# Delta heads: the order of scan round and inversion hop on TensorE in even steps

### What is the reference?

```python
def gated_delta_chunked(q, k, v, g, beta, s0):
    ...
    lower = jnp.where(strict, jnp.einsum('bnhik,bnhjk->bnhij', kb, kc) * decay, 0.0)
    a_mat = lower + jnp.eye(CHUNK, dtype=lower.dtype)
    rhs = jnp.concatenate([vc * bc[..., None], kb * jnp.exp(gc)[..., None]], axis=-1)
    sol = lax.linalg.triangular_solve(a_mat, rhs, left_side=True, lower=True, unit_diagonal=True)
    u, w = sol[..., :dv], sol[..., dv:]
    ...
    def step(s, xs):
        qg_i, kd_i, u_i, w_i, attn_i, gl_i = xs
        v_new = u_i - jnp.einsum('bhck,bhkv->bhcv', w_i, s)
        o = jnp.einsum('bhck,bhkv->bhcv', qg_i, s) + jnp.einsum('bhij,bhjv->bhiv', attn_i, v_new)
        s = s * jnp.exp(gl_i)[..., None, None] + jnp.einsum('bhck,bhcv->bhkv', kd_i, v_new)
        return s, o
```

### What does the change do?

In `pe_mix` the block of the scan moves behind the block of the hop, unaltered. In odd steps there is no hop, so nothing changes there. The programs of the other engines, the waits and the semaphores stay as they are.

```diff
@@ def pe_mix, for n, for u:
                 pe_gates(e, n, u)
-                m, r = n - 1, u % 3
-                if 0 <= m < NG:
-                    ...
-                    if r == 0:
-                        e.wait_ge(sem('sab'), G + 1)
-                        ...
-                    elif r == 1:
-                        ...
-                        e.wait_ge(sem('xb'), G + 1)
-                        e.matmul(PS['s'][:, 0:128], TTB[m % 2][:, G % 4, :], XB[p][:], start=True, stop=True).then_inc(sem('tx'), 1)
-                    else:
-                        ...
-                        e.wait_ge(sem('vns'), G + 1)
-                        ...
                 m, k = n, u // 2 + 1
                 if 0 <= m < NG and u % 2 == 0:
                     ...
                     ins.then_inc(sem('pm'), 1)
                 elif n < 0:
                     pe_ada(e, n, u)
+                m, r = n - 1, u % 3
+                if 0 <= m < NG:
+                    ...
+                    (the same block, unaltered)
                 pe_item(e, T)
                 pe_fill(e, T)
```

More of the change, by code:

```diff
@@ L1099, in pe_mix @@
                 pe_gates(e, n, u)
-                m, r = n - 1, u % 3
-                if 0 <= m < NG:
[L1102 to L1105, removed]
-                    if r == 0:
-                        e.wait_ge(sem('sab'), G + 1)
[L1108 to L1117, removed]
-                    elif r == 1:
-                        e.wait_ge(sem('re'), 5 * m + 5)
-                        e.wait_ge(sem('xb'), G + 1)
-                        e.matmul(PS['s'][:, 0:128], TTB[m % 2][:, G % 4, :], XB[p][:], start=True, stop=True).then_inc(sem('tx'), 1)
-                    else:
-                        if G >= 1:
-                            e.wait_ge(sem('oo'), G)
-                        e.wait_ge(sem('vns'), G + 1)
[L1126 to L1130, removed]
                 m, k = n, u // 2 + 1
@@ L1171, in pe_mix @@
                     pe_ada(e, n, u)
+                m, r = n - 1, u % 3
+                if 0 <= m < NG:
+                    G, h = 4 * m + u // 3, m // 4
+                    s = G % 16
+                    p, zy = G % 2, s in (0, 4)
+                    x, yc = xchunk(s), ychunk(s)
+                    if r == 0:
+                        e.wait_ge(sem('sab'), G + 1)
+                        if G >= 1:
+                            e.wait_ge(sem('vn'), G)
+                            e.wait_ge(sem('oq'), oqc(G - 1))
+                        ins = e.matmul(PS['s'][:, 0:128], kz(h, x), SAb[p][:, 0, :], start=True, stop=zy)
+                        if not zy:
+                            e.matmul(PS['s'][:, 0:128], kz(h, yc), SAb[p][:, 1, :], start=False, stop=True)
+                            if s >= 8:
+                                e.matmul(PS['s'][:, 128:256], KQZ[h % 2][:, x - 8, 128:256], SAb[p][:, 0, :], start=True, stop=False)
+                            ins = e.matmul(PS['s'][:, 128:256], KQZ[h % 2][:, yc - 8, 128:256], SAb[p][:, 1, :], start=s < 8, stop=True)
+                        ins.then_inc(sem('ks'), 1)
+                    elif r == 1:
+                        e.wait_ge(sem('re'), 5 * m + 5)
+                        e.wait_ge(sem('xb'), G + 1)
+                        e.matmul(PS['s'][:, 0:128], TTB[m % 2][:, G % 4, :], XB[p][:], start=True, stop=True).then_inc(sem('tx'), 1)
+                    else:
+                        if G >= 1:
+                            e.wait_ge(sem('oo'), G)
+                        e.wait_ge(sem('vns'), G + 1)
+                        e.matmul(PS['g'][:, 0:128], KTZ[h % 2][:, x, :], VNS[p][:], start=True, stop=True)
+                        e.matmul(PS['g'][:, 128:256], KTZ[h % 2][:, yc, :], VNS[p][:], start=True, stop=True)
+                        e.wait_ge(sem('vn'), G + 1)
+                        tfree(e, ('gm', m, 0))
+                        e.matmul(PS['g'][:, 256:384], ATT[m % 3][:, G % 4, :], VN[p][:], start=True, stop=True).then_inc(sem('av'), 1)
                 pe_item(e, T)
```

### Where does the old version spend its time?

How to read it: one execution, slowest core, us unless ns; L and a number is a source line. 1 busy time by engine, 2 the same in 40 slices (tenths; PEclk the granted TensorE clock), 3 DMA queues, 4 the chain that set the end, 5 groups by cost and what they waited for, 6 DMA issues and landing times.

```text
span 2185.2 us, 37731 instructions; the slowest of 8 cores (2166.7 to 2185.2 us)
## 1 busy us (share of the span) xinstructions
PE 1758.4 (80%) x12356; PEld 1090.3 (50%) x12356; DVE 995.3 (46%) x2401; ACT 687.0 (31%) x1535; POOL 564.8 (26%) x814
## 2 busy tenths in 40 slices
PE   2217788888788888898788658968999999999982
PEld 0114565666556555664343314535666656666541
DVE  1516566676666767564666782372222210000024
ACT  1214455463545546443343331253111110000000
POOL 0122456454545545451000000230101011010111
PEclk9558879798897979898788658979999999999996
DMA  9896845554554555222332306878565698655896
GB/s 252 132 169 100 138 78 99 90 95 77 91 93 81 84 93 99 45 52 52 46 64 38 55 13 176 138 150 166 98 105 98 106 149 163 103 98 99 132 171 186
DMA packets 93480, 233.54 MB, mean 107 GB/s; under 512 B 9584, under 2 KB 46704, under 8 KB 93296
## 3 DMA queue, kind: packets, MB, share of 16 engines
q0 software_dynamic: 47808, 173.63, 49.0%
q1 hardware_dynamic: 45488, 57.51, 9.2%
HBM read 385.62 MB, written 19.08 MB: 185 GB/s over the span
## 4 chain that ended last, share of the span: by engine, by line
PE 62%; DVE 13%; DMA 9%; issue 8%; POOL 3%; ACT 2%; SPq 1%; DVEq 0%; another core or an unknown queue 0%; POOLq 0%; ACTq 0%
PE ps_f L1001 14%; PE ps_j L1941 5%; PE ps_j L1962 5%; PE ps_f L1941 4%; PE ps_i L1152 4%; DMA wb<-w_ada 4%; PE ps_f L1962 4%; PE ps_j L1167 4%; PE ps_i L1941 2%; PE ps_g L1962 2%; PE ps_g L1941 2%; DMA wb<-w 2%; PE ps_i L1962 2%; DMA x<-xT 2%; PE ps_f L1923 1%
## 5 line engine op out<-in xcount | busy, mean ns | idle before, releaser
L1001 PE MATMUL ps_f<-hT,wb 128*128 128x512 bf16 (+1 forms) x2240 | 495.8, 364 | 12.0 <-DVE yk L1652 9.2
L1001 PEld LDWEIGHTS ps_f<-hT,wb 128*128 128x128 bf16 x2240 | 215.3, 105 | 162.7 <-issue 53.3
L453 POOL DMA_DIRECT2D wb<-w x156 | 82.8, 531 | 612.9 <-PE ps_j L1941 106.1
L2074 DVE TENSOR_TENSOR rt<-rl 128x384 bf16<-128x384 f32 x128 | 71.4, 558 | 251.3 <-ACT rl L2009 251.3
L1268 ACT ACTIVATE qq<-ps_i 128x512 fp32r<-128x512 f32 x160 | 95.6, 598 | 211.8 <-PE ps_i L1152 211.4
L1602 DVE CAST pr<-ps_j 128x512 fp32r<-128x512 f32 x128 | 88.3, 690 | 98.6 <-PE ps_j L1167 98.4
L1941 PE MATMUL ps_j<-h,wb 128*128 128x384 bf16 x688 | 117.6, 329 | 7.5 <-ACT h L2003 6.9
L1962 PE MATMUL ps_j<-rt,wb 128*128 128x384 bf16 x704 | 120.9, 326 | 3.0 <-DMA wb<-w 3.0
L874 POOL TENSOR_TENSOR sdc<-sr,egh 128x256 f32<-128x256 f32 x112 | 71.0, 634 | 201.7 <-DVE sr L1585 195.1
L1980 ACT ACTIVATE sqt<-ft 128x384 bf16<-128x384 f32 x32 | 16.7, 523 | 336.8 <-DVE ft L2045 336.8
L1941 PE MATMUL ps_f<-h,wb 128*128 128x384 bf16 x672 | 112.8, 326 | 0.0
(11 more groups left out here) (382 smaller groups left out, 3451.8 us busy)
## 6 DMA issues: line engine op xcount, KB each, us to landing
wb<-w POOLq DMA_DIRECT2D x156, 512.0 KB, 5.3
wb<-w_ada POOLq DMA_DIRECT2D x96, 512.0 KB, 7.4
wb<-w_in POOLq DMA_DIRECT2D x56, 512.0 KB, 6.1
bc<-scr_rows SPq DMA_DIRECT2D x64, 192.0 KB, 5.1
wb<-w_out POOLq DMA_DIRECT2D x22, 512.0 KB, 7.5
x<-xT SPq DMA_DIRECT2D x4, 2560.0 KB, 40.5
x<-xT SPq DMA_DIRECT2D x4, 1536.0 KB, 20.7
x_d<-x SPq DMA_DIRECT2D x2, 3072.0 KB, 19.9
```

The source lines that it names most:

```text
L453: e.dma_start(wb(i)[:].rearrange("p k n -> p (k n)"), wsrc[key[0]][key[1]]).then_inc(sem('w%d' % (i % NR)), 16)
L1001: ins = e.matmul(PS[bank][:, 0:wd], wb(i)[:, kc, :], hT[:, kc, c0:c0 + wd], start=kc == 0, stop=kc == 15)
L2074: e.tensor_tensor(RT[c // 16][:, c % 16, part(p)], r, r, ALU.mult).then_inc(sem('rt'), 1)
```

### What were the times without the change?

| what | value |
|---|---|
| median time | 2182.65 us |
| profiled execution: its own time, and its span | 2186.73 us, 2185.2 us |
| spans of the eight cores | 2166.7 to 2185.2 us |
| PE busy, share of the span | 1758.4 us, 80% |
| DVE, ACT, POOL busy | 995.3, 687.0, 564.8 us |
| PE busy from 400 to 600 us (granted clock 0.84) | 165.86 of 200 us |
| PE busy from 600 to 800 us (granted clock 0.85) | 168.34 of 200 us |
| DVE, ACT, POOL busy from 400 to 600 us | 130.12, 100.92, 104.69 us |

### Faster or slower?

New time over old: 0.9739, so faster.

The kernel takes 2126.46 us (2125.25 to 2128.65, 4 runs) against 2183.73 us before, run beside it. The ratio is 0.9739 with a 95% interval of 0.9719 to 0.9759: 57.3 us, or 2.6%, faster.

A forecast was written before the change was run, and what follows sets the result against it. The prediction took TensorE, with its waits in the scan's loop, to bound the stage of the delta heads. 54 us hidden less 26 and 4 us given back made 24 us, so 2159 us, range 2128 to 2192 us.

The forecast's parts named there:

- the sum: Stage of the delta heads: 54 us hidden, less 26 and 4 us given back, makes 24 us, so 2159 us.
- The waits hidden: At u = 0 and 6 the hop, put ahead of part 0, can hide about 49 x 1.1 = 54 us.
- The reading of where they stood: Two of three wait lines placed at u = 0; the other's 33, about one per each of 32 groups, at u = 6.
- The time given back: Emptying of ps_j slips at u = 2 and 8, QQ waits at u = 4: 26 and 4 us lost.
- the hops at u = 4 and 10: Hops two steps after u = 2 and 8 wait where fills are narrow or missing: 0.8 us in half of 64 cases.
- The 4 us for the hop at u = 6: At u = 4 QQ waits behind the three copies of the scan, put at a few us, 4 in the sum.
- The wait for the state at u = 3 and 9: Short gaps move there, but VectorE makes the state before emptying the hop's bank, so little wait was expected.
- The net of idle time: TensorE's waits in the stage of the delta heads: 54 - 26 - 4 = 24 us gained.
- The way to the other side: Chain of hops becomes the limit: 64 emptyings cost 1.2 us each, 77 us lost against 54 won; slower by over 0.2%: 0.20.

### Why the forecast had the direction and missed the size

- **The main cause.** In even steps TensorE used to stand before part 0 of the scan, which needs the state that VectorE was still making, with the next hop of the inversion ready behind it. With the hop first these waits at u = 0 and 6 fell from 74.7 to 6.6 us (core 0). Net of new waits, that took 22.9 us of idle time out of the stage on core 3. Because TensorE idled less it was also granted a higher clock, 0.90 instead of 0.87, and the same matmuls were busy 29.7 us less (631.4 to 601.7 us), most of it by the clock. Together that is the 52.6 us by which the stage shrank on this core. On core 5, the slowest before, the stage shrank by 57.0 us, and the kernel gained 57.3.
- **The step that failed: the sum had no term for the clock.** It counted hidden waits minus new waits, 24 us in all, and came to 2159 us with 2128 as its lower end; measured were 2126.5 us. It priced a microsecond of idle time at a microsecond and took the busy time as fixed. With four matmuls of unread work put into each of the old waits, in the old order, the kernel was 28.3 us faster, the clock 0.92 and its own matmuls busy 25 us less. So less idle time alone raises the clock, also where it is filled with work that nobody reads.
- **How much the clock is worth.** The two levels are 1.2 and 2.4 GHz. By the clock records of the trace the stage of core 3 stood at the lower one for 194.1 us before and for 138.5 us after, and TensorE was busy for 170.0 and 121.7 us of that. An estimate from these figures: at the upper level the same work takes half the time, as a fill of four matmuls does (1.93 and 1.03 us), so the clock gave (170.0 - 121.7) / 2 = 24 of the 29.7 us.
- **The rest of the busy time, 5 to 6 us, is not the clock.** It is mainly the first four matmuls of the hop: counted past the end of the matmul before them, and with time at the lower level halved, they took 71.5 us at u = 2 to 8 before and 62.1 us after, when they stand behind a fill instead of a part of the scan. Smaller changes the other way took back about 4 us. With the hop first at u = 2, 4, 8 and 10 alone these matmuls took 59.7 us, and with it first at u = 0 and 6 alone 71.3 us. This explains most of what the latter kernel (2138.4 us) lost against the full change: it idled 2.2 us less and stood at the lower level for about as long (140.7 us), but was busy 12.8 us more. Why these matmuls are cheaper behind a fill was not tried.
- **The waits hidden: right, but undersized.** 49 waits times a hop of 1.1 us gave 54 us; the measured fall is 68 us. The reading of where they stood was off as well: on core 0, 31 waits stood at u = 0 and only 22 at u = 6, not one in each group. And the state is also made earlier, since VectorE empties the hop's bank sooner: with the hop first at u = 2, 4, 8 and 10 alone the waits at u = 0 and 6 were 62.4 us instead of 74.7, and the kernel took 2169.6 us, 12.5 less.
- **The time given back: undersized too, and in the wrong place.** 30 us were allowed for it, and about 42 came back. 26 us were put on the hops at u = 4 and 10, whose bank is now emptied behind three operations of the scan. These hops waited about 2 us: VectorE's emptying did slip, but two steps of fill lie between and cover it. The 4 us for the hop at u = 6 were right (4.6). What came back instead was the hop at u = 0, from 5.6 to 23.0 us, since GpSimd has the start matrix ready only then, and the hop at u = 8, from under 1 to 7.8 us; neither had a term. The wait for the state at u = 3 and 9 went from 5.2 to 22.2 us, where little was expected.
- **The net of idle time was right by luck.** It was put at 24 us, and 22.9 were measured, but only because the hidden waits and the returned ones were both some 12 to 14 us too small.
- **The way to the other side, 2206 us, did not come.** The chain of hops did not become the limit: the hops at u = 4, 6 and 8 wait 14.7 us in all.

In the timelines shown, ScalarE and VectorE took their work in program order. In a step u = 2 the hop's bank was full from 894.31 us, and VectorE came to it at 895.47 us, after three operations of the scan. The Trainium skill says the same in PSUM — Partial Sum Buffer, section "Engine vs sequencer instructions": their queues are strictly first in, first out. So TensorE's order was changed against theirs without any of them following, and only the slack decided that this was cheap.

### What carries over to other kernels?

Where an engine alternates between two chains in a fixed order, put the work that is already ready in front of the wait whose data comes last, and look for each of the other waits at where the short gap moves to: here 68 us went and about 42 came back. In a stage in which TensorE idles in many waits of a microsecond or two, read the granted clock too and give it a term of its own (here 22.9 us of idle time went with about 24 us through the clock). The exchange is not fixed: with the hop first at u = 2, 4, 8 and 10 alone 4.2 us of idle time went and the clock did not rise. A quick test is to put unread matmuls into the waits: if the kernel gets faster, the clock is part of the price of idling.

### What did the hardware show that was not expected?

Unread work made the kernel faster: 252 matmuls more, 28.3 us less. On core 3 the share of idle time in the stage and the granted clock go roughly together over six kernels. The last column is the time at the lower level, by the clock records of the trace:

| kernel | stage us | idle us | idle share | granted clock | us at 1.2 GHz |
|---|---|---|---|---|---|
| before | 749.9 | 118.5 | 15.8% | 0.87 | 194.1 |
| hop first at u = 2, 4, 8, 10 | 741.4 | 114.3 | 15.4% | 0.87 | 199.6 |
| full change | 697.3 | 95.6 | 13.7% | 0.90 | 138.5 |
| hop first at u = 0, 6 | 707.9 | 93.3 | 13.2% | 0.90 | 140.7 |
| old order, unread matmuls | 722.2 | 87.8 | 12.2% | 0.92 | 118.9 |
| full change, unread matmuls | 697.6 | 83.7 | 12.0% | 0.93 | 104.6 |

Before the change no idle gap of TensorE in this stage of core 3 was longer than 2.7 us, and the clock was at the lower level for 194.1 of 749.9 us all the same. The Trainium skill, TensorE: Matmul & The Clock Gate, section "What's actually happening", says that the throttled state is the default and that activity releases it. The six kernels agree with that in the main: the two with the largest idle share have the lowest clock and the two with the smallest the highest. Within the first two pairs of the table the kernel that idles less has slightly more time at the lower level, so the idle share alone does not fix the clock. What else does was not tried.
